# Memory attention: first step's scores queued between the query linear's tiles

### What does this kernel compute?

```
def memory_cross_attention(h, mem_n, w_q, w_kv, w_xo):
    q = jnp.einsum('bsd,de->bse', h, w_q).reshape(b, s, XA_HEADS, XA_HEAD_DIM)
    kv = jnp.einsum('bmd,de->bme', mem_n, w_kv).reshape(b, m, 2, XA_HEADS, XA_HEAD_DIM)
    k, v = kv[:, :, 0], kv[:, :, 1]
    scores = jnp.einsum('bshd,bmhd->bhsm', q, k).astype(jnp.float32) * (XA_HEAD_DIM ** -0.5)
    probs = jax.nn.softmax(scores, axis=-1).astype(v.dtype)
    o = jnp.einsum('bhsm,bmhd->bshd', probs, v).reshape(b, s, XA_HEADS * XA_HEAD_DIM)
    return jnp.einsum('bse,ed->bsd', o, w_xo)

x = x + memory_cross_attention(rms_norm_2(x, norm_xa_g), mem_n, w_q, w_kv, w_xo)
x = x + peer_ffn(rms_norm_2(x, norm_peer_g), w_pq, subkeys, u, v)
```

### What was edited?

The query linear's tiles 0 and 1 are followed on TensorE by the scores of step 0, then by tiles 2 and 3, the turning of step 0, and the scores of step 1. VectorE scales chunks 0 and 1 ahead of the norm's eight products, chunks 2 and 3 behind them. A query tile's scores for two heads share one bank (5 or 6), where before each head had half a bank of its own; chunks 4 to 7 of the queries go to banks 2 and 4 in turn. The other engines' orders follow.

More of the change, by code:

```diff
@@ L97 @@
 FREE = []
+OWN_BANKS = {"x_q": (4, (2, 4))}
+BANK = []
+BEFORE = []
 CHUNK_UNIT = []
@@ L105, in _plan, with chunk @@
     counts, unit, lows = {"a": 0, "d": 0}, 0, {"v": 0, "p": 0}
-    for e in "adadaaaa":
+    held = {}
+    def chunk(e, bank):
         counts[e] += 1
-        unit += 1
+        BEFORE.append(held.get(bank))
+        held[bank] = len(FREE)
+        BANK.append(bank)
         FREE.append((e, counts[e]))
         CHUNK_UNIT.append(unit)
+    for e in "adadaaaa":
+        unit += 1
+        chunk(e, OUT_BANKS[len(FREE) % BANKS])
     for name, tiles, width, who in _LIN:
@@ L122, in _plan @@
                 if t % 2:
-                    counts[who] += 1
-                    FREE.append((who, counts[who]))
-                    CHUNK_UNIT.append(unit)
+                    chunk(who, OUT_BANKS[len(FREE) % BANKS])
             else:
@@ L128, in _plan @@
                     unit += 1
-                    counts[e] += 1
-                    FREE.append((e, counts[e]))
-                    CHUNK_UNIT.append(unit)
+                    r0, own = OWN_BANKS.get(name, (0, None))
+                    r = len(FREE) - ln.chunk0 - r0
+                    chunk(e, OUT_BANKS[len(FREE) % BANKS] if own is None or r < 0 else own[r % len(own)])
             TILE_UNIT.append(unit)
@@ L758, in freed_wait @@
                 if i is None:
-                    e, n = FREE[q - BANKS]
-                    pe.wait_ge(freed[e], n)
+                    if BEFORE[q] is not None:
+                        e, n = FREE[BEFORE[q]]
+                        pe.wait_ge(freed[e], n)
                     return
@@ L800, in feat_tile @@
                                 for u in range(2 - part):
-                                    last = mm(ps[:, OUT_BANKS[q % BANKS], 0:SEQ], w[u][:, k, m * P:(m + 1) * P], src[part][:, k, :],
+                                    last = mm(ps[:, BANK[q], 0:SEQ], w[u][:, k, m * P:(m + 1) * P], src[part][:, k, :],
                                               start=(part == 0 and k == 0 and u == 0), stop=(part == 1 and k == DC - 1))
@@ L810, in feat_tile @@
                         mid()
-                    o = ps[:, OUT_BANKS[q % BANKS], 0:SEQ]
+                    o = ps[:, BANK[q], 0:SEQ]
                     wk_ = lambda u, k: w[u][:, k, m * P:(m + 1) * P]
@@ L824, in raw_tile @@
                 wide = WIDE if n in SHIFTED else SEQ
-                outs = [ps[:, OUT_BANKS[(ln.chunk0 + 2 * t + m) % BANKS], 0:wide] for m in range(2)]
+                outs = [ps[:, BANK[ln.chunk0 + 2 * t + m], 0:wide] for m in range(2)]
                 for m in range(2):
@@ L854, in tok_tile @@
                         mid()
-                    product(ps[:, OUT_BANKS[q % BANKS], 0:2 * P], lambda u, k: w[u][:, k, :],
+                    product(ps[:, BANK[q], 0:2 * P], lambda u, k: w[u][:, k, :],
                             lambda u, k: src[u][:, k, m * P:(m + 1) * P], 0, DC, True, True, left=True
@@ L898, in ffn @@
                     w = wparts(g)
-                    product(ps[:, OUT_BANKS[q % BANKS], 0:SEQ], lambda u, k: w[u][:, k - WO_K * half, :],
+                    product(ps[:, BANK[q], 0:SEQ], lambda u, k: w[u][:, k - WO_K * half, :],
                             lambda u, k: (GUH, GUL)[u][:, k, :], WO_K * half, WO_K * (half + 1), half == 0, half == 1
@@ L919, in scores @@
                         u = 2 * s + qt
-                        if s and kind == "X" and s > s0:
-                            pe.wait_ge(exp_ready, u - 1)
-                        elif s:
+                        if s:
                             pe.wait_ge(logits_ready, u - 1)
-                        nk = SEQ if kind == "X" or qt == 1 else P
+                        nk = SEQ if qt == 1 else P
                         if kind == "B":
@@ L930, in scores @@
                             o = ps_s[qt][:, m, 0:nk]
[L931 to L936, removed]
+                            if kind == "A":
                                 r = slice(64 * m, 64 * m + 64)
@@ L984, in values @@
                     last.then_inc(pv_done, 1)
+                if kind == "X":
+                    return wide_scores, turn_probs, values
                 scores(s0)
@@ L1048, in _ @@
                 for m in range(TT):
-                    last = product(ps[:, OUT_BANKS[(ln.chunk0 + 6 + m) % BANKS], 0:2 * P], lambda u, k: w[u][:, k, :],
+                    last = product(ps[:, BANK[ln.chunk0 + 6 + m], 0:2 * P], lambda u, k: w[u][:, k, :],
                                    lambda u, k: (HH, HL)[u][:, k, m * P:(m + 1) * P], k, k + 1, k == 0, k == DC - 1, left=True)
@@ L1263, in take @@
                 assert FREE[q][0] == "a"
-                f(dst, ps[:, OUT_BANKS[q % BANKS], 0:SEQ], func, **kw).then_inc(freed["a"], 1)
+                f(dst, ps[:, BANK[q], 0:SEQ], func, **kw).then_inc(freed["a"], 1)
             def bias_part(k):
@@ L1296, in slot_ @@
                     act.wait_ge(freed["d"], at(i, BODY, FREE[q + 1][1] - 2))
-                    f(silu[:, t % 2, :], ps[:, OUT_BANKS[q % BANKS], 0:SEQ], ACT.Silu).then_inc(freed["a"], 1)
+                    f(silu[:, t % 2, :], ps[:, BANK[q], 0:SEQ], ACT.Silu).then_inc(freed["a"], 1)
                     act.wait_ge(freed["d"], at(i, BODY, FREE[q + 1][1]))
@@ L1364, in exps @@
                         b = 2 * qt + m
-                        src, sign = (ps_s[qt][:, m, 0:nk], 1.0) if kind == "X" else (LG[:, qt, m, 0:nk], -1.0)
+                        src, sign = (ps_x[qt][:, m, 0:nk], 1.0) if kind == "X" else (LG[:, qt, m, 0:nk], -1.0)
                         last = f(EX[par][:, qt, m, 0:nk], src, ACT.Exp, bias=nmax[:, par, b:b + 1], scale=sign,
@@ L1401, in output, with turned_copy @@
                         f(SQ[:, c - 1:c + 1, :], OT[:, c - 1:c + 1, :], ACT.Square).then_inc(sub_sq, 1)
[L1403 to L1406, removed]
+                def turned_copy(s):
                     act.wait_ge(turned, s + 1)
@@ L1414, in attention @@
                     last.then_inc(probsT_ready, 1)
+                if kind == "X":
+                    return turned_copy, output
+                exps(s0)
+                for s in range(s0, s1):
+                    if s + 1 < s1:
+                        exps(s + 1)
+                    turned_copy(s)
                     if kind == "A" and s - s0 in (3, 5, 7):
@@ L1513, in _ @@
                     act.wait_ge(units_done, CHUNK_UNIT[qq])
-                    f(QTH[:, q, :], ps[:, OUT_BANKS[qq % BANKS], 0:SEQ], ACT.Copy, scale=HD ** -0.5).then_inc(qh_ready, 1)
+                    f(QTH[:, q, :], ps[:, BANK[qq], 0:SEQ], ACT.Copy, scale=HD ** -0.5).then_inc(qh_ready, 1)
                     f(KH[:, q, :], KS[:, q, :], ACT.Copy).then_inc(kh_ready, 1)
@@ L1612, in _ @@
             norm_high(N_XA, second=True)
-            for t in range(1, 4):
-                split(LIN["x_q"].tile0 + t + 2)
-                if t > 1:
-                    for q in (2 * t, 2 * t + 1):
-                        take("x_q", q, QT[:, q, :], scale=(D // 4) ** -0.5)
-            attention("X")
+            turned_copy, output = attention("X")
+            s0, s1 = STEP0["X"], STEP0["X"] + 1
+            split(LIN["x_q"].tile0 + 3)
+            exps(s0)
+            split(LIN["x_q"].tile0 + 4)
[9 more added lines that the diff above has]
+            output(s1)
             residual("x_o", N_PEER)
@@ L1778, in raw_out @@
                 dve.wait_ge(units_done, CHUNK_UNIT[q])
-                return ps[:, OUT_BANKS[q % BANKS], 0:SEQ + 1]
+                return ps[:, BANK[q], 0:SEQ + 1]
             def take(name, q, op):
@@ L1785, in take @@
                 assert FREE[q][0] == "d"
-                op(ps[:, OUT_BANKS[q % BANKS], 0:SEQ]).then_inc(freed["d"], 1)
+                op(ps[:, BANK[q], 0:SEQ]).then_inc(freed["d"], 1)
             def ffn(n, w_in, w_out, gate0, nxt, ada, raw_n=None, begin=None):
@@ L1807, in slot_ @@
                     dve.wait_ge(hidden_lo, at(i, BODY, FC * n + t + 1))
-                    v.tensor_tensor(graw[:, t % 2, :], ps[:, OUT_BANKS[q % BANKS], 0:SEQ], silu[:, t % 2, :], ALU.mult
+                    v.tensor_tensor(graw[:, t % 2, :], ps[:, BANK[q], 0:SEQ], silu[:, t % 2, :], ALU.mult
                                     ).then_inc(freed["d"], 1)
@@ L1893, in logits @@
                     if kind == "X":
-                        v.reduce_max(nmax[:, par, 2 * qt:2 * qt + 2], ps_s[qt][:, :, 0:SEQ], axis=AX.X, negate=True
+                        v.reduce_max(nmax[:, par, 2 * qt:2 * qt + 2], ps_x[qt], axis=AX.X, negate=True
                                      ).then_inc(logits_ready, 1)
@@ L2197, in _ @@
                     dve.wait_ge(units_done, CHUNK_UNIT[qq])
-                    step(v.scalar_tensor_tensor(CG[:, q, :], ps[:, OUT_BANKS[qq % BANKS], 0:SEQ], col("b_pw2", q), CG[:, q, :],
+                    step(v.scalar_tensor_tensor(CG[:, q, :], ps[:, BANK[qq], 0:SEQ], col("b_pw2", q), CG[:, q, :],
```

(14 more changed lines are left out.)

### What did one profiled run look like?

How to read it: one execution, slowest core, us unless ns; L and a number is a source line. 1 busy time by engine, 2 the same in 40 slices (tenths; PEclk the granted TensorE clock), 3 DMA queues, 4 the chain that set the end, 5 groups by cost and what they waited for, 6 DMA issues and landing times.

```text
span 2160.8 us, 32710 instructions
## 1 busy us (share of the span) xinstructions
PE 1885.5 (87%) x12448; PEld 1588.1 (73%) x12448; DVE 1646.1 (76%) x2910; ACT 875.2 (41%) x1408; POOL 513.7 (24%) x459
## 2 busy tenths in 40 slices
PE   4999997999999998899999999989877667667676
PEld 4999885999999997799999999979422222222222
DVE  5886777887878778764569998747987877887765
ACT  3443446544554445654445445555212112212111
POOL 0110001111101110211120001422554554444541
PEclk7999997999999998999999999999988888888888
DMA  7888871587758786255444444526999999999996
GB/s 314 318 314 335 306 263 40 203 334 276 278 189 337 281 280 260 91 183 176 162 170 176 175 177 176 176 99 241 416 422 423 422 422 423 422 423 422 423 422 258
DMA packets 88787, 606.34 MB, mean 281 GB/s; under 512 B 9763, under 2 KB 11059, under 8 KB 21468
## 3 DMA queue, kind: packets, MB, share of 16 engines
q1 hardware_dynamic: 37708, 245.03, 31.4%
q0 software_dynamic: 37040, 270.57, 30.1%
q10 hardware_dynamic: 13920, 89.15, 10.5%
HBM read 601.53 MB, written 3.18 MB: 280 GB/s over the span
## 4 chain that ended last, share of the span: by engine, by line
PE 29%; DMA 22%; DVE 6%; ACT 2%; issue 1%; DVEq 0%; POOLq 0%; ACTq 0%
DMA row_pair<-in_peer_uv,mod_ring 22%; PE ps L770 21%; PE ps L1164 3%; PE ps L801 2%; DVE row_pair L2327 2%; DVE w_lo L1696 1%; PE ps L833 1%; DVE work L1748 1%; PE ps L867 0%; DVE work L1932 0%; ACT diag L1663 0%; DVE work L2108 0%; PE ps L975 0%; ACT w_hi L1186 0%; PE ps L1120 0%
## 5 line engine op out<-in xcount | busy, mean ns | idle before, releaser
L1696 DVE TENSOR_TENSOR w_lo<-raw,w_hi 128x2048 fp32r<-128x2048 f32 (+1 forms) x248 | 526.3, 2123 | 227.8 <-ACT w_hi L1186 227.4
L1164 PE MATMUL ps<-row_pair,diag 128*128 128x512 f32 x768 | 433.9, 726 | 188.8 <-ACT diag L1663 188.8
L1186 ACT ACTIVATE w_hi<-raw 128x2048 fp32r<-128x2048 f32 (+1 forms) x248 | 439.8, 1775 | 254.1 <-PE ps L770 186.6
L770 PE MATMUL ps<-HH,w_hi 128*128 128x256 f32 x1904 | 535.3, 281 | 1.3 <-DVE w_lo L1696 1.3
L770 PE MATMUL ps<-HL,w_hi 128*128 128x256 f32 x1904 | 534.2, 281 | 0.0
L770 PE MATMUL ps<-HH,w_lo 128*128 128x256 f32 x1904 | 533.3, 280 | 0.0
L1164 PEld LDWEIGHTS ps<-row_pair,diag 128*128 128x128 f32 x768 | 172.3, 232 | 449.8 <-ACT diag L1663 240.7
L2327 DVE SCALAR_TENSOR_TENSOR row_pair<-row_pair,HTOK 128x1024 f32<-128x1024 f32 x256 | 313.5, 1225 | 131.8 <-DMA row_pair<-in_peer_uv,mod_ring 130.3
L743 POOL DMA_INDIRECT row_pair<-in_peer_uv,mod_ring x256 | 312.4, 1220 | 340.6 <-PE ps L1164 264.8
L770 PEld LDWEIGHTS ps<-HH,w_lo 128*128 128x128 f32 x1904 | 358.6, 188 | 0.0
L770 PEld LDWEIGHTS ps<-HL,w_hi 128*128 128x128 f32 x1904 | 358.6, 188 | 0.0
(11 more groups left out here) (312 smaller groups left out, 2952.5 us busy)
## 6 DMA issues: line engine op xcount, KB each, us to landing
raw<-in_f_in SPq DMA_DIRECT2D x88, 1024.0 KB, 4.9
mod_ring<-in_ada ACTq DMA_DIRECT2D x74, 1024.0 KB, 6.8
raw<-in_f_out SPq DMA_DIRECT2D x64, 704.0 KB, 5.6
raw<-in_mix_a SPq DMA_DIRECT2D x16, 1024.0 KB, 4.9
raw<-in_mix_g SPq DMA_DIRECT2D x8, 1024.0 KB, 4.7
raw<-in_pq SPq DMA_DIRECT2D x8, 1024.0 KB, 5.7
first<-in_ada ACTq DMA_DIRECT2D x4, 1024.0 KB, 12.8
raw<-in_a_q SPq DMA_DIRECT2D x4, 1024.0 KB, 8.2
```

The costliest lines, as they stand in the source:

```text
L770: ins = mm(out_, ops[1] if left else ops[0], ops[0] if left else ops[1], start=(first and k == k0 and n == 0), stop=(last and k == k1 - 1 ...
L1164: last = mm(ps[:, 2 * t + c, :], diag[:, d, :], row_v(k)[:, c * 512:(c + 1) * 512], start=False, stop=False)
L1186: f(slot(w_hi, g), slot(raw, g), ACT.Copy).then_inc(hi_ready, 1)
L1696: v.tensor_tensor(slot(w_lo, g), slot(raw, g), f32(slot(w_hi, g)), ALU.subtract).then_inc(low["v"], 1)
```

### What were the times without the change?

| what | value |
|---|---|
| median of 3 runs | 2168.3 us (2165.43 to 2174.0) |
| the profiled execution | 2162.62 us, span 2160.8 us |
| TensorE matmuls busy | 1885.5 us, 87% of the span |
| VectorE busy | 1646.1 us, 76% |
| ScalarE busy | 875.2 us, 41% |
| TensorE, 1400.00 to 1422.60 us (query linear) | 21.87 us busy of 22.60, granted clock 1.00 |
| TensorE, 1422.60 to 1430.20 us (scores) | 7.42 us busy of 7.60, granted clock 1.00 |
| TensorE, 1430.20 to 1443.00 us (softmax to values) | 7.94 us busy of 12.80, granted clock 0.87 |

### What happened to the run time?

New time over old: 0.9976, so close to no change.

The changed kernel took 2161.68 us (median of 13 runs, 2155.38 to 2167.36), the kernel before beside it 2167.12 us (13 runs, 2163.02 to 2174.0). The ratio is 0.9976, 95% interval 0.9966 to 0.9986: a gain of 3.0 to 7.4 us, 5.2 in the middle. Both intervals hold gains from 3.0 to 4.8 us.

The account below looks back on a forecast made before the run. TensorE was taken to set the end, through waits alternating with the softmax's engines. A tail 6.8 us shorter less 5.4 us of delay gave 1.4 us, put at 2 for better overlap: 2166 us, between 2160 and 2172.

Parts of the forecast that it names:

- What the change costs ahead of the last query tile: Query linear's last tiles: early scores 3.8 us, waiting for VectorE about 0.6, tile 3 stalled by ScalarE about 1; together 5.4.
- the sum: Stretch around the change: 6.8 us saved behind the last query tile less 5.4 us by its later end, 1.4 gained.
- the term for the second softmax: Behind the last query tile: step 1's softmax, about 4.75 us from the end of its scores to its turn.
- the whole tail: New chain from the last query tile to the output linear: turns, scores, softmax, copies and value product, 18.0 us.
- The wait ahead of that product: TensorE idle 1.20 us before the second value product, claimed fillable by an earlier softmax; ScalarE's copies and splits there about 2.4.
- The old tail of 24.8 us: Kernel before, last query tile's end at 1422.2 us to the output linear at 1447.00; new chain claimed 6.8 us shorter.
- The strongest way to a slower kernel: ScalarE's exponentials, split and take hold tile 3 for 4 us, kernel near 2170 us; slower by over 0.5% given 0.04.

### Why was the prediction right in its direction and too small?

**The main cause.** Step 0's softmax now runs under the last two query tiles, so TensorE no longer stands for 3.7 us ahead of the two turns of the probabilities. It shows in the stretch from the first matmul of the query linear's raw tiles to the first of the output linear. With the new order alone, each head's scores still in a half bank of its own, the stretch fell to 46.01 us, where three traces of the old order, with the attention behind all four query tiles, took 49.64, 50.00 and 51.09; the 50.00 is the kernel before with nothing but a query tile's scores for two heads packed into one bank. The mean gain of three traces each is 3.7 us. Of it 2.4 are the overlap itself, measured with TensorE's waits filled in both orders, and about 1.35 are TensorE's clock, which fell in all three of those old-order traces, and not in the one trace of that order in which its waits were filled.

**The time.** Forecast were 2166 us and 2 us of gain. Measured were 2161.68 us against 2167.12, 5.4 us between the medians and 3.0 to 7.4 by the interval; the changed kernel, run once more, took 2163.12 us, a gain of 0.7 to 4.8. The stretch accounts for 3.7 us, which lies in both intervals. The 5.2 us in the middle of the first interval are not shown anywhere in the traces. What comes after the stretch takes 713.8 to 716.9 us in the old order's four traces and 714.8 to 716.6 in the new order's four, so no gain shows there. What comes ahead, the same code in both, starts the stretch anywhere from 1397.36 to 1404.10 us, and on the mean of four traces each 2.1 us later in the new order; the granted clock up to there was 0.97 in the trace that came to it first and 0.96 in the last. Whether the first runs were lucky by some 1.5 us stays open.

**What the change costs ahead of the last query tile: right within half a microsecond.** Forecast were 3.8 us of scores, 0.6 us of waiting for VectorE and about 1 us in which tile 3 waits for ScalarE to empty a bank, together 5.4. Measured were 4.21 us for the early scores with their wait (from 1414.14 to 1418.35 us, 0.68 of it waiting) and 1.04 us ahead of tile 3. An old wait of 0.33 us ahead of tile 3 vanished, which the sum had not taken off. So tile 3 started 5.0 us later: 23.91 us after the first raw matmul, 18.95 before.

**What follows the last query tile: the term for the second softmax was mis-sized.** The forecast took 4.75 us from the end of step 1's scores to their turn, the old order's distance, and 18.0 us for the whole tail. The old distance holds work of step 0 as well: its scaling, and a wait of 1.17 us for its turn, before VectorE could scale step 1 (before, then the changed kernel):

```profile
1431.07 1.29 DVE L1932 TENSOR_TENSOR work<-work,rscale 128x512 f32<-128x512 f32 x2
...
1433.62 1.29 DVE L1932 TENSOR_TENSOR work<-work,rscale 128x512 f32<-128x512 f32 x2 [1.17 <-PE ps L962]
```

```profile
1437.81 1.29 DVE L1974 TENSOR_TENSOR work<-work,rscale 128x512 f32<-128x512 f32 x2
```

In the changed order step 0 is through by then. Step 1's scaling ends at 1439.10 us, 3.4 us behind the scores, and the turn follows right behind the first value product of 3.6 us. So the tail took 16.2 us at full clock (1431.08 to 1447.30 us in the changed kernel's second trace): 1.3 us less for this term, and 0.4 because the first turn and step 1's scores took 4.5 us together, not 4.9. In the changed kernel's first trace it was 17.9, near the 18.0, but only because the second value product took 5.41 us there, most of it at half clock. The wait ahead of that product, 1.20 us, was named as one that an earlier softmax can fill; it grew to 2.38, which the sum had right with about 2.4.

**The step that failed: the clock was left out of the sum.** The old tail of 24.8 us, from the end of the last query tile to the output linear, was taken as if it were a constant. It held a drop of the clock: the second turn took 1.97 us there for 1.09 at full clock, the first value product 4.26 for 3.62, together 1.5 us. With the old order's waits filled with matmuls whose result nothing reads, the drop did not appear and the stretch took 48.35 us; with the new order's waits filled it was 45.98. The change closes the pair of waits (2.20 and 1.46 us around a turn of 1.09 us) behind which the clock fell in all three traces of the old order; in its own order the clock fell in one trace of three, behind a wait of 2.38 us. The Trainium skill says in "TensorE: Matmul & The Clock Gate", section "What's actually happening", that a hardware block sets the clock to one of two rates by how busy the array has been recently. The traces agree: 0.50 and 1.00 are the levels in this stretch, and in the two traces with filled waits it stayed at 1.00.

**Luck in the sum.** Both tails had been put too long, the old one by 1.5 us of clock and the new one by 1.8, and the two misses nearly cancelled. With the waits filled it is 29.4 us from the start of tile 3 to the output linear in the old order (1418.43 to 1447.81) and 22.1 in the new (1428.01 to 1450.08), 7.3 apart where 6.8 were forecast. Less the 4.9 us by which tile 3 starts later there, that is 2.4 us of gain; the sum gave 1.4, and the step from there to the forecast 2 us had no row behind it.

**The other side.** The strongest way to a slower kernel was that ScalarE holds tile 3 for 4 us. It held it for 1.04 us in the changed kernel's first trace, 0.97 in its second.

**The packing** played no part that the traces show: the maximum over the packed bank took 692 ns, 691 ns over two half banks, and with the packing alone the stretch took 50.00 us.

### What carries over to other kernels?

Where two steps of an attention need different slices of the queries, the first step can start as soon as its slices are there; its softmax then no longer stops TensorE where enough matrix work stands behind it, here two tiles of about 5.9 us each. What is left of the price is what the earlier start itself makes wait, here 0.68 and 1.04 us. Price such a move by the waits it closes, but look also at the granted clock behind those waits: two short waits with little matrix work between them cost more than their own length, here 1.9 us on the mean of three traces beyond 3.7 us of waiting. Where a sum takes a length from a trace of before, look whether the clock fell in it. When the effect is some thousandths, compare the same stretch in several traces; one pair of traces gave half of what three pairs gave.

### What did the runs show of the hardware?

A drop of TensorE's clock from 2.4 to 1.2 GHz came behind waits no longer than 2.38 us. In the old order it came in each of three traces, lasted about 3.4 us in two of them and 6.8 in the third, and the stretch took 1.3 to 2.7 us longer than in the filled kernel (49.64, 50.00 and 51.09 against 48.35); the same program showed the short and the long form in two executions. In the new order it came in one of three, at the same waits. With matmuls in the waits it came in neither order, one trace of each.
